# Sixteen small parameter loads moved from ScalarE's queue to the sync queue, and their transposes from between blocks 1 and 2 to between blocks 0 and 1

### What is the reference?

```python
mod = (silu(c) @ ada_w + ada_b)[:, None, :]            # c: 9 x 1024, ada_w: 1024 x 6144
sh1, sc1, g1, sh2, sc2, g2 = split(mod, 6)
h = rms_norm(x, norm1_g) * (1 + sc1) + sh1
z = h @ w_in                                           # 1024 x 1792
u_pool, v_conv, g_conv, x_lru, g_lru = split(z)
o = concat(pool_mixer(u_pool, state_pool, pool_w, pool_scale),
           conformer_conv(v_conv, g_conv, state_conv, conv_dw, conv_b, conv_ln_g, conv_ln_b),
           rglru_mixer(x_lru, g_lru, state_lru_conv, state_lru_h, lru_conv_w, ...))
x = x + g1 * (o @ w_out)
h = rms_norm(x, norm2_g) * (1 + sc2) + sh2
x = x + g2 * moe_ffn(h)                                # 32 experts, top 4, clamped SwiGLU
return rms_norm(x, final_g), the new states
```

### What was edited?

Sixteen of the 34 loads go to the sync queue, between the second and the third piece of `ada_w`, and x goes behind the fourth piece instead of the second. ScalarE's queue keeps the four of `cvs`, the six of the block diagonal matrices and the eight of `ng2`, in this order, and the last 14 have a semaphore of their own, for which TensorE waits before the gates and VectorE before `scale_rows`. TensorE turns the parameters after block 0 instead of block 1, and ScalarE copies them out there; it takes the squares of x behind block 1 instead of block 0. VectorE works out the constants after the low parts of the first four pieces of `w_in`.

```diff
-PRM_LOADS, BC_LOADS = 34, 3
+PRM_LOADS, CVS_LOADS, BD_LOADS, BC_LOADS = 16, 4, 14, 3
@@ sync
+            def load_p(dst, src):
+                sp.dma_start(dst, src).then_inc(prm_loaded, 16)
+            def small_loads():
+                load_p(ng[:, :], norm1_g)
+                load_p(cv[0:CW, :], conv_dw[0])
+                load_p(cv[31:32, :], conv_b)
...
+                load_p(st_lru[:, :], state_lru_conv[0].rearrange("b r c -> (b r) c"))
+                load_p(st_h[:, :], state_lru_h[0])
             for c in range(ADA_A):
+                if c == 2:
+                    small_loads()
                 load(c, ada[:, 4 * (c % 2):4 * (c % 2) + 4, (c // 2) * 512:(c // 2 + 1) * 512])
-                if c == 1:
+                if c == 3:
                     sp.dma_start(x1[:, 0:TT - 1, :], x_prompt[0].rearrange("(t p) d -> p t d", p=P))\
                         .then_inc(x_loaded, 16)
                     sp.dma_start(x1[0:NB, TT - 1, :], x_sample.rearrange("b s d -> (b s) d")).then_inc(x_loaded, 16)
@@ scalar
-            def small_loads():
...
+            def block_loads():
                 act.wait_ge(cvs_zero, 1)
                 for r in range(4):
                     n = len(range(r, CW, 4))
-                    load_p(cvs[32 * r:32 * r + n, :], conv_dw[0, r:CW:4, :])
+                    act.dma_start(cvs[32 * r:32 * r + n, :], conv_dw[0, r:CW:4, :]).then_inc(cvs_loaded, 16)
                 act.wait_ge(bd_zero, 1)
                 for j in range(2):
                     q = slice(64 * j, 64 * j + 64)
-                    load_p(bd_pool[q, :, q], pool_w[0].rearrange("(m j) i o -> j i m o", j=2)[j])
-                    load_p(bd_a[q, :, q], lru_wa[0].rearrange("(m j) i o -> j i m o", j=2)[j])
-                    load_p(bd_x[q, :, q], lru_wx[0].rearrange("(m j) i o -> j i m o", j=2)[j])
+                    for dst, src in ((bd_a, lru_wa), (bd_x, lru_wx), (bd_pool, pool_w)):
+                        act.dma_start(dst[q, :, q], src[0].rearrange("(m j) i o -> j i m o", j=2)[j]).then_inc(bd_loaded, 16)
+                for q in range(8):
+                    act.dma_start(ng2[32 * (q % 4):32 * (q % 4) + 32, q // 4, :],
+                                  norm2_g[:, P * q:P * q + P].to_broadcast([32, P])).then_inc(bd_loaded, 16)
...
                 if n == 0:
+                    small_parameters()
+                if n == 1:
                     squares()
-                if n == 1:
-                    small_parameters()
@@ vector
             dve.wait_ge(prm_done, 1)
-            constants()
             dve.wait_ge(modT_ps, 1)
...
             for i in range(1, 4):
                 lo(C_WIN + i)
+            constants()
...
             def scale_rows(n):
                 dve.wait_ge(chunk_used, C_ADAB + 2 * n + 2)
+                dve.wait_ge(bd_loaded, 16 * BD_LOADS)
@@ tensor
             def small_parameters():
                 pe.wait_ge(prm_loaded, 16 * PRM_LOADS)
+                pe.wait_ge(cvs_loaded, 16 * CVS_LOADS)
...
             for n in range(4):
-                if n == 2:
+                if n == 1:
                     small_parameters()
                 ada_block(n, 2 * n)
...
                 if m == 0:
                     pe.wait_ge(conv_ev, 2)
+                    pe.wait_ge(bd_loaded, 16 * BD_LOADS)
```

More of the change, by code:

```diff
@@ L246, in trunk_program @@
         c_loaded, x_loaded, prm_loaded, bd_zero = sem("c_loaded"), sem("x_loaded"), sem("prm_loaded"), sem("bd_zero")
+        cvs_loaded, bd_loaded = sem("cvs_loaded"), sem("bd_loaded")
         consts_done, pool_chain, dve_chain, act_chain = (
@@ L410, in _ @@
             wout = w_out[0].rearrange("(k p) n -> p k n", p=P)
+            def load_p(dst, src):
[4 more added lines that the diff above has]
+                load_p(cv[31:32, :], conv_b)
+                load_p(cv[32:33, :], conv_ln_g)
+                load_p(cv[33:34, :], conv_ln_b)
+                load_p(cv[34:35, :], pool_scale)
+                load_p(lr[0:LW, :], lru_conv_w[0])
+                load_p(lr[4:5, :], lru_conv_b)
+                load_p(lr[5:6, :], lru_ba)
+                load_p(lr[6:7, :], lru_bx)
+                load_p(lr[7:8, :], lru_lambda)
+                load_p(st_pool[:, :], state_pool[0].rearrange("b r c -> (b r) c"))
+                for a in range(2):
+                    load_p(st_conv[:, a, :], state_conv[0, 4 * a:4 * a + 4].rearrange("b r c -> (b r) c"))
+                load_p(st_lru[:, :], state_lru_conv[0].rearrange("b r c -> (b r) c"))
+                load_p(st_h[:, :], state_lru_h[0])
             for c in range(ADA_A):
+                if c == 2:
+                    small_loads()
                 load(c, ada[:, 4 * (c % 2):4 * (c % 2) + 4, (c // 2) * 512:(c // 2 + 1) * 512])
-                if c == 1:
+                if c == 3:
                     sp.dma_start(x1[:, 0:TT - 1, :], x_prompt[0].rearrange("(t p) d -> p t d", p=P))\
@@ L744, in small_loads @@
                     q = slice(64 * j, 64 * j + 64)
-                    load_p(bd_pool[q, :, q], pool_w[0].rearrange("(m j) i o -> j i m o", j=2)[j])
-                    load_p(bd_a[q, :, q], lru_wa[0].rearrange("(m j) i o -> j i m o", j=2)[j])
-                    load_p(bd_x[q, :, q], lru_wx[0].rearrange("(m j) i o -> j i m o", j=2)[j])
-                assert loads[0] == PRM_LOADS
+                    for dst, src in ((bd_a, lru_wa), (bd_x, lru_wx), (bd_pool, pool_w)):
[3 more added lines that the diff above has]
+                                  norm2_g[:, P * q:P * q + P].to_broadcast([32, P])).then_inc(bd_loaded, 16)
             act.wait_ge(c_loaded, 32)
             ac.activation(modA[0:NC, 0:D], c_all[:, :], ACT.Sigmoid).then_inc(silu_done, 1)
-            small_loads()
+            block_loads()
             def small_parameters():
```

### What did one profiled run look like?

How to read it: one execution, slowest core, us unless ns; L and a number is a source line. 1 busy time by engine, 2 the same in 40 slices (tenths; PEclk the granted TensorE clock), 3 DMA queues, 4 the chain that set the end, 5 groups by cost and what they waited for, 6 DMA issues and landing times.

```text
span 1400.8 us, 19277 instructions
## 1 busy us (share of the span) xinstructions
PE 1287.2 (92%) x8255; PEld 580.1 (41%) x8255; DVE 275.2 (20%) x530; ACT 199.0 (14%) x351; POOL 109.2 (8%) x169
## 2 busy tenths in 40 slices
PE   2889978953999999999999999999999999999977
PEld 1776956753333333333333333333333333333312
DVE  1651594556000100101000000001001010001007
ACT  3514233210000100000100000000111001000112
POOL 2010031000000000000100000010010001000000
PEclk9999978955999999999999999999999999999968
DMA  9550577184899999999999999999999999999971
GB/s 314 179 154 31 172 284 252 76 341 177 341 352 422 420 420 421 421 408 409 409 408 419 420 415 421 421 420 398 421 414 420 420 421 421 420 421 422 417 306 61
DMA packets 95077, 486.45 MB, mean 347 GB/s; under 512 B 13649, under 2 KB 21852, under 8 KB 45302
## 3 DMA queue, kind: packets, MB, share of 16 engines
q1 hardware_dynamic: 83306, 461.15, 82.0%
q0 software_dynamic: 8608, 20.82, 4.0%
q10 hardware_dynamic: 3076, 3.22, 0.7%
HBM read 470.26 MB, written 18.04 MB: 349 GB/s over the span
## 4 chain that ended last, share of the span: by engine, by line
PE 81%; DMA 7%; SPq 4%; DVE 4%; ACTq 1%; issue 1%; ACT 1%; POOL 0%; DVEq 0%
PE psum L1818 58%; PE psum L1503 5%; PE psum L1498 3%; PE psum L1499 3%; PE psum L1500 3%; SPq L461 2%; PE psum L1950 2%; DMA raw<-in_moe_w_gate 2%; PE psum L1808 2%; DMA bd_x<-in_lru_wx 1%; PE psum L1934 1%; PE psum L1652 1%; ACTq L716 1%; DMA g2s<-mod_scratch 1%; DMA raw<-in_w_out 1%
## 5 line engine op out<-in xcount | busy, mean ns | idle before, releaser
L1818 PE MATMUL psum<-raw,xb 128*64 128x512 f32 (+1 forms) x1920 | 304.5, 513 | 1.1 <-DMA raw<-in_moe_w_gate 1.1
L1818 PE MATMUL psum<-raw,aT 128*64 128x512 f32 (+1 forms) x1728 | 300.9, 532 | 2.9 <-DMA raw<-in_moe_w_down 2.7
L1818 PE MATMUL psum<-raw,xa 128*64 128x512 f32 x1280 | 283.5, 595 | 0.0
L1422 DVE TENSOR_SCALAR act_t<-psum 128x512 f32<-128x512 f32 (+1 forms) x46 | 28.4, 642 | 898.4 <-PE psum L1818 898.4
L1818 PEld LDWEIGHTS psum<-raw,xb 128*64 128x64 f32 (+1 forms) x1920 | 100.3, 126 | 190.5 <-issue 174.3
L1818 PEld LDWEIGHTS psum<-raw,aT 128*64 128x64 f32 (+1 forms) x1728 | 98.5, 129 | 186.1 <-issue 166.9
L1818 PEld LDWEIGHTS psum<-raw,xa 128*64 128x64 f32 x1280 | 88.4, 137 | 169.6 <-issue 169.6
L626 POOL DMA_INDIRECT xrow<-h_scratch,gidx x24 | 27.5, 1145 | 503.0 <-PE psum L1503 458.5
L940 ACT ACTIVATE glu<-psum 128x512 f32<-128x512 f32 (+1 forms) x46 | 24.3, 559 | 293.0 <-PE psum L1818 293.0
L1498 PE MATMUL psum<-hT_hi,w_hi 128*128 128x260 f32 x208 | 59.4, 286 | 0.0
L1499 PE MATMUL psum<-hT_lo,w_hi 128*128 128x260 f32 x208 | 58.8, 283 | 0.0
(11 more groups left out here) (373 smaller groups left out, 962.8 us busy)
## 6 DMA issues: line engine op xcount, KB each, us to landing
raw<-in_moe_w_gate SPq DMA_DIRECT2D x128, 1024.0 KB, 26.6
raw<-in_moe_w_up SPq DMA_DIRECT2D x128, 1024.0 KB, 26.1
raw<-in_moe_w_down SPq DMA_DIRECT2D x128, 1024.0 KB, 27.3
raw<-in_ada_w SPq DMA_DIRECT2D x24, 1024.0 KB, 9.1
raw<-in_w_in SPq DMA_DIRECT2D x7, 1024.0 KB, 11.5
x<-in_x_prompt SPq DMA_DIRECT2D x2, 2048.0 KB
raw<-in_w_out SPq DMA_DIRECT2D x4, 1024.0 KB, 14.3
yrow_a<-y_scratch SPq DMA_DIRECT2D x2, 2048.0 KB, 12.3
```

The source lines that it names most:

```text
L1422: v.tensor_scalar(act_t[:, b, 0:bank.shape[1]], bank, 8.0, -6.0, ALU.min, ALU.max).then_inc(u_done, 1)
L1818: last = mm(out[w * g4:w * g4 + w, :], x, weights[:, 8 * w * g4:8 * w * g4 + 8 * w], start=start, stop=stop)
```

### How fast was the old version?

| | before |
|---|---|
| time, median of 3 runs (lowest to highest) | 1403.6 us (1402.92 to 1405.71) |
| time of the profiled execution | 1402.59 us |
| span of the profiled execution | 1400.8 us |
| TensorE matmul busy | 1287.2 us, 92% of the span |
| VectorE / ScalarE / GpSimd busy | 275.2 / 199.0 / 109.2 us |
| DMA | 486.45 MB, mean 347 GB/s |

### What was predicted before the run?

Bound before: the wait for bd_x; after: the weights' arrival. Last piece at about 40 us, first input projection piece at 42 to 43, conversion 1.9, scaling about 45 instead of 54.00: 9 us gained, 1394.5 us (range 1390.0 to 1399.5).

### What happened to the run time?

The edit hardly moved the run time (-0.25%).

| | before | after |
|---|---|---|
| time, median of 20 runs each (lowest to highest) | 1404.24 us (1400.33 to 1409.0) | 1400.24 us (1397.55 to 1406.09) |
| ratio, 95% interval | | 0.9975 (0.9965 to 0.9984) |
| time / span of the profiled execution | 1402.59 / 1400.8 us | 1399.18 / 1397.4 us |

The ratio is a gain of 3.5 us, by its interval of 2.2 to 4.9 us; 9 us were forecast, and 1400.24 us lies above the stated range. A second timing of the same changed kernel, 10 runs beside 31 of the kernel before, gave a ratio of 0.9967 (0.9948 to 0.9985), which is 4.6 us (2.1 to 7.3).

A forecast was written before the change was run, and what follows sets the result against it.

The forecast's parts named there:

- The wait for `bd_x` as the bound before: First stage: TensorE's transposes wait until 36.32 us for bd_x, with modulation blocks 2 and 3 behind them; scaling starts at 54.00.
- The last piece should land at about 40 us: Sync queue: 11.0 MB ahead of the last weight piece, small loads included, so it lands at about 40 us.
- a hole of 1 to 2 us for the 16 issues: Sync queue: 16 load issues of about 0.3 us may leave a hole of 1 to 2 us before the third piece.
- The scaling then starts at about 45 us: ScalarE: first input projection piece lands at 42 to 43 us, converts in 1.9, then scaling starts at about 45, not 54.00.
- A shift of this point passes through whole: From the scaling of the transposed x to the kernel's end: the 9 us gained at its start reach the end whole.
- The constants and the later waits: VectorE's 5 us of constants fit its 11.4 us wait before the short convolution; later waits find the block loads landed.
- The way to a slower time: Early small and block loads hold up the weight pieces until 57 us, not 40; time 1407 us; slower by over 0.2%: 0.04.

### Why was the prediction wrong?

The main cause of the outcome: before, one semaphore counted all 34 small loads, and TensorE stood until `bd_x`, a block that no transpose reads, landed at 36.3 us. Without that wait the stage ends by the landing of the last piece of weights at 41.2 us and the 7.4 us of work that must follow it, so that the scaling of the transposed x starts at 48.61 us instead of 54.00, 5.4 us earlier; the time fell by 3.5 us (2.2 to 4.9 us by the interval), 4.6 us in a second timing. With nothing but separate semaphores, one for the block loads and `ng2` and one for `cvs`, and all loads and transposes left in place, the kernel took 1397.8 us against 1404.1 before (6.2 us gained by the ratio, 4.2 to 8.1 by its interval), and the scaling started at 47.33 us: the move of the 16 loads to the sync queue and the earlier transposes were not needed for the gain. Of the 9 us that were forecast, 3.6 were missing when the scaling started, and up to there the trace shows where they went; what is missing beyond that, about 1.9 us, stays open.

**The wait for `bd_x` as the bound before.** Right, as the run with the separate semaphores shows: the transposes started at 30.12 us instead of 36.32, though `bd_x` landed at 36.0 us as before.

**"The last piece should land at about 40 us", with a hole of 1 to 2 us for the 16 issues.** Nearly right: 41.23 us. But it landed at 41.07 us before the change as well, so the loads in front made no hole that reached it. The queue's bytes to 37 us gave the order of size; the piece's own landing was 1.2 us later. The Trainium skill says the same of the move as a whole ("DMA: Bandwidth & Descriptors", section "Issuing engines are not separate DMA queues"): transfers started by ScalarE's or the sync engine run on the same 16 DMA engines and interleave. The trace agrees, with 41.07 against 41.23 us.

**"The scaling then starts at about 45 us".** This is the step that failed. The prediction let the first piece of `w_in` end the stage: landing at 42 to 43 us, then 1.9 us of conversion. The piece landed at 43.95 us and ScalarE had converted it at 46.14 us, 1.1 us later than forecast. But ScalarE then stood for another 2.47 us, as what ended last was the chain on TensorE behind the last piece of `ada_w`, which the sum left out: the half block 1.94 us, ScalarE's copies 1.1 us, the transposes of modA and x 3.78 us, 0.4 us to the scaling. From 41.23 us this makes 48.61 us, and 5.4 us of lead instead of 9. The kernel before shows the same chain:
```profile
48.13 2.27 PE L1559 MATMUL psum<-raw,cT 128*9 128x128 f32 x64
...
50.48 1.11 ACT L780 ACTIVATE modA<-psum 9x128 f32<-9x128 f32 x4 [1.64 <-PE psum L1559]
...
51.65 1.17 PE L1503 MATMUL psum<-ident,modA 9*128 9x9 f32 x16 [1.24 <-ACT modA L780]
...
52.68 1.66 PE L1503 MATMUL psum<-ident,x 8*128 8x8 f32 x16
```
From the copies at 50.48 us to the scaling at 54.00 us it takes 3.5 us, and with half of the 2.27 us ahead of them about 4.7 us. By this estimate the chain would have ended at 45.9 us, just ahead of the conversion. So to have left it out would have cost little if it had run as in the kernel before; it took 7.4 us instead, and the next point is why.

**The clock, which the sum did not have.** The change leaves TensorE waiting between the last pieces, 4.02 us ahead of the fifth. From the changed kernel's windows (us, busy us of PE, PEld, DVE, ACT and POOL with counts, granted clock, share and GB/s of the DMA engines):
```profile
29.00:33.00 4.00, 0.04 (x4) 0.00 (x0) 0.00 (x0) 3.11 (x8) 0.00 (x0) 0.95 1.05 389
...
44.40:48.60 4.20, 4.20 (x32) 4.18 (x32) 1.60 (x7) 1.74 (x1) 0.00 (x0) 0.50 1.05 346
```
The granted clock was 1.00 from 29.2 to 32.6 us, when nothing ran, then fell to 0.50, the lower of its two levels (1.2 GHz), and stayed there over the last four half blocks and the transposes: 1.89 us for a half block, 1.87 and 2.89 us for the transposes, where the kernel before, whose clock is on record as 1.00 from 48.9 us on, took 1.17 and 1.66 us for the latter. (For the time ahead of the wait the profile gives 1.00 too, but the two half blocks at 24.89 us took 3.60 us, nearly as long as two at 0.50. By the durations no block of the changed kernel ran as fast as at 1.00 in this stage, so what it lost is a gain that the kernel before had at the end.)

With a few added matmuls in these waits the clock was 1.00 up to 45.4 us, a half block took 1.06 us, and the scaling started at 46.70 us, 0.65 us behind the end of the conversion. With the separate semaphores alone the transposes fill the wait of TensorE, which comes to the last block behind the landing of its last piece, and there too the work behind runs at 1.00. To put the transposes back between blocks 1 and 2 of the changed kernel was not enough: TensorE still waited 1.81 us for the last piece, the transposes of modA took 1.87 us at 0.50, and the scaling started at 48.20 us. So about 1.9 us of the lead were lost to the clock in the profiled execution, and the second profile of the changed kernel has the same 0.50 and the scaling at 48.55 us. The Trainium skill ("TensorE: Matmul & The Clock Gate", section "HAM oscillation — how this bites in real kernels") describes short groups of matmuls between waits for transfers, which run throttled time and again; the trace agrees in kind, with the 0.50 behind the wait of 4.02 us.

**"A shift of this point passes through whole".** Open, and not borne out by the first timing: the profiles, two of each kernel, put the lead at the scaling at 5.4 to 6.0 us, and the time fell by 3.5 us (2.2 to 4.9), by 4.6 us (2.1 to 7.3) in the second timing. In the first profiles the lead of 5.4 us is 6.5 us at the experts' first matmul and 3.4 us at the end, but the first profile of the kernel before has the shortest expert stage of eight (1051.3 us; 1054.2 in its second). From the scaling to the end the eight profiles need 1346.8 to 1349.8 us, whatever was done ahead, and this spread is larger than what is missing. With the separate semaphores alone the lead of 6.7 us lies within the 4.2 to 8.1 us of its timing. But the lead of 7.3 us that the kernel with a few added matmuls had in its profiled execution did not show in its median of 8 (1401.87 us, 3.9 us by the ratio, 1.1 to 6.7). Whether a part is lost on the way, or the executions that were not profiled had less of a lead, stays open.

**The constants and the later waits.** Right: VectorE's wait ahead of the short convolution went from 11.4 to 6.2 us, and the last load of the block matrices landed at 13.8 us, the last of `ng2` at 21.6 us, long before their readers.

**The way to a slower time.** The loads did not hold up the pieces. Its price was added up wrong as well: with the last piece at 57 us, and the 5 us that the forecast puts between it and the scaling, the scaling starts at 62 us, 8 us later than before, and the time would be near 1412 us; 1407 us takes the 57 us for the scaling itself.

### What carries over to other kernels?

When a wait is taken away, the new end of the stage is the latest arrival that is left plus all the work that needs it, on every engine down to the next stage's first instruction; add that chain up from the rows of before, and take no other candidate for the end until it is longer. Look also at which granted clock those rows ran: here they give about 4.7 us, and the chain took 7.4 us because the change had left TensorE idle ahead of it. Look first at what a semaphore counts: a count that mixes early and late loads can be split without moving a single load, and here that was worth 6.2 us against 3.5 and 4.6 us for the whole rearrangement. Work that can fill a wait is better put where it keeps TensorE going past the last arrival: with the semaphores alone it did, and what followed ran at 1.00; with a wait of 1.81 us left, the transposes behind it ran at 0.50.

### What did the runs show of the hardware?

- Two orders of the small loads, on two queues, moved the landing of the last piece by 0.16 us (41.07 and 41.23 us; 41.12 and 41.17 us in the second profiles), with the DMA engines at a share of about 1.0 in both.
- The 44 added matmuls of 9 x 128 columns took 9.67 us, 0.22 us each, at a granted clock of 1.00, while the 16 of a half block with the same shape took 1.06 us there, 0.07 us each. The added ones all write the same 9 partitions of one bank, those of a half block go round four groups of partitions. That this is the reason was not tried.
- Executions of one program differ by 9 us in time (1400.33 to 1409.0 us before), and by 11 us with a few added matmuls (1392.94 to 1404.24 us); short stretches at half clock come and go in the profiles; a difference of 2 us between two single profiles says little behind the point where they part.
